# Memory-token transfers issued by GpSimd instead of SyncE, and one ScalarE step moved ahead, in a decoder-layer kernel

### What does this kernel compute?

```python
hn = rms_norm(h, attn_norm_g[l])
proj = hn @ w_in[l]
q_a, k_a, v_a, c_q, c_kv, k_r, q_m = jnp.split(proj, IN_SPLITS, axis=-1)
...
kv_m = (rms_norm(mem, mem_norm_g[l]) @ w_mem_kv[l]).reshape(b, m_len, 2, MEM_HEADS, MEM_HEAD_DIM)
k_m = rms_norm(kv_m[:, :, 0], mem_k_norm_g[l])
v_m = kv_m[:, :, 1]
y_m = memory_cross_attention(q_m, k_m, v_m)
h = h + jnp.concatenate([y_a, y_b, y_m], axis=-1) @ w_out[l]
fn = rms_norm(h, ffn_norm_g[l])
h = h + (jax.nn.silu(fn @ w_gate[l]) * (fn @ w_up[l])) @ w_down[l]
```

### Which lines change?

The eight `mem` entries leave SyncE's list, and GpSimd issues the same eight transfers, with the same waits, after its copies of the tokens of the core. In ScalarE's order `hi.xs.3.1` stands ahead of `x_hi.4` and `x_sq.4`.

```diff
-    x_sq.2 x_hi.2 hi.xs.1.1 hi.xs.2.0 x_hi.3 hi.xs.2.1 x_sq.3 hi.xs.3.0 x_hi.4 x_sq.4 hi.xs.3.1 hi.xs.4.0
+    x_sq.2 x_hi.2 hi.xs.1.1 hi.xs.2.0 x_hi.3 hi.xs.2.1 x_sq.3 hi.xs.3.0 hi.xs.3.1 x_hi.4 x_sq.4 hi.xs.4.0
...
-    cm.7 o1.1 gu0.0 uq.1 mem.2 uq.0 o0.2 m.7 mem.1 uv.0 o0.6 o0.5 o0.1 o1.3 o1.7 mem.3 gu0.1 mem.0 causal o0.0
-    m.1 o0.3 m.0 gu0.2 m.6 gu0.3 o0.7 gu0.4 m.2 o1.4 gu0.5 o0.4 m.3 mem.4 m.4 gu0.6 mem.5 gu0.7 mem.6 gu1.0 m.5
-    mem.7 o1.5 gu1.1 o1.6
+    cm.7 o1.1 gu0.0 uq.1 uq.0 o0.2 m.7 uv.0 o0.6 o0.5 o0.1 o1.3 o1.7 gu0.1 causal o0.0 m.1 o0.3 m.0 gu0.2 m.6
+    gu0.3 o0.7 gu0.4 m.2 o1.4 gu0.5 o0.4 m.3 m.4 gu0.6 gu0.7 gu1.0 m.5 o1.5 gu1.1 o1.6
...
-                elif kind == "mem":
-                    sp.wait_ge(slot_done, (LAST_X if i < MN else AT["m", i - MN]) + 1)
-                    sp.dma_start(mem_raw[:, mem_at(2 * i):mem_at(2 * i) + 2], dram["memT"][i]).then_inc(mem_in[i], 16)
...
+            for j in range(KC // 2):
+                pool.wait_ge(slot_done, (LAST_X if j < MN else AT["m", j - MN]) + 1)
+                G.dma_start(mem_raw[:, mem_at(2 * j):mem_at(2 * j) + 2], dram["memT"][j]).then_inc(mem_in[j], 16)
```

### What does the profiler show before the change?

One profiled execution on the slowest core, in us unless ns is written; L12 is line 12 of the kernel. 1 busy time (PEld: TensorE's weight loads), 2 busy tenths in 40 slices (PEclk: granted clock), 3 DMA queues, 4 the chain that ended last, 5 costly groups with the idle time before them and its releaser, 6 DMA issues.

```text
span 612.9 us, 7194 instructions; the slowest of 8 cores (606.8 to 612.9 us)
## 1 busy us (share of the span) xinstructions
PE 493.7 (81%) x2480; PEld 252.7 (41%) x2480; DVE 142.5 (23%) x269; ACT 124.2 (20%) x215; POOL 6.3 (1%) x29
## 2 busy tenths in 40 slices
PE   3969999998999998999999766666666766566567
PEld 2857754473368785433333222122121211134334
DVE  2635364665443564030000000000000000000000
ACT  4533423844443543120000000000000000000000
POOL 2000000000000000000000000000000000000000
PEclk9999999998999999699999999999999999999999
DMA  7998999999998898899999999999999999999997
GB/s 214 294 309 279 320 340 344 340 346 319 338 333 298 278 309 282 298 325 346 346 346 346 325 342 345 348 346 347 320 344 348 343 348 342 326 345 346 336 347 226
DMA packets 32577, 198.81 MB, mean 324 GB/s; under 512 B 4256, under 2 KB 5408, under 8 KB 10656
## 3 DMA queue, kind: packets, MB, share of 16 engines
q1 hardware_dynamic: 32400, 198.24, 95.8%
q10 hardware_dynamic: 144, 0.13, 0.1%
HBM read 197.83 MB, written 0.52 MB: 324 GB/s over the span
## 4 chain that ended last, share of the span: by engine, by line
PE 41%; SPq 40%; DMA 12%; issue 3%; ACT 2%; DVE 2%; DVEq 0%; ACTq 0%
SPq L579 38%; PE bank L782 15%; DMA raw<-w_gate_up 6%; PE bank L654 5%; PE bank L655 4%; PE bank L656 4%; DMA raw<-w_down 4%; DMA x_sb<-xT 3%; SPq L582 1%; PE bank L693 1%; PE bank L694 1%; PE bank L695 1%; PE bank L892 1%; PE bank L806 1%; PE bank L906 1%
## 5 line engine op out<-in xcount | busy, mean ns | idle before, releaser
L782 PE MATMUL bank<-raw,hg 128*64 128x512 f32 x704 | 161.9, 597 | 45.6 <-DMA raw<-w_gate_up 45.1
L782 PEld LDWEIGHTS bank<-raw,hg 128*64 128x64 f32 x704 | 50.2, 136 | 149.1 <-issue 149.0
L782 PE MATMUL bank<-raw,hid 128*64 128x512 f32 x176 | 42.8, 601 | 24.5 <-DMA raw<-w_down 23.5
L806 PE MATMUL bank<-raw,hid 128*64 128x256 f32 x352 | 44.6, 384 | 21.6 <-DMA raw<-w_down 21.2
L1362 DVE TENSOR_TENSOR w_lo<-raw,w_hi 128x1024 fp32r<-128x1024 f32 (+3 forms) x36 | 37.4, 1045 | 51.8 <-ACT w_hi L1050 51.7
L1159 ACT ACTIVATE lifted<-bank 128x512 f32<-128x512 f32 (+1 forms) x17 | 10.0, 591 | 187.7 <-PE bank L782 181.3
L654 PE MATMUL bank<-xg_hi,w_hi 128*128 128x512 f32 (+1 forms) x96 | 35.5, 370 | 15.3 <-DVE w_lo L1362 9.9
L806 PEld LDWEIGHTS bank<-raw,hid 128*64 128x64 f32 x352 | 28.4, 136 | 37.8 <-issue 32.2
L1050 ACT ACTIVATE w_hi<-raw 128x1024 fp32r<-128x1024 f32 (+3 forms) x36 | 33.3, 935 | 50.8 <-PE bank L722 28.4
L655 PE MATMUL bank<-xg_lo,w_hi 128*128 128x512 f32 (+1 forms) x96 | 35.0, 364 | 0.0
L656 PE MATMUL bank<-xg_hi,w_lo 128*128 128x512 f32 (+1 forms) x96 | 34.9, 364 | 0.0
(11 more groups left out here) (226 smaller groups left out, 486.6 us busy)
## 6 DMA issues: line engine op xcount, KB each, us to landing
raw<-w_gate_up SPq DMA_DIRECT2D x88, 1024.0 KB, 32.0
raw<-w_down SPq DMA_DIRECT2D x41, 1024.0 KB, 33.5
raw<-w_own SPq DMA_DIRECT2D x16, 1024.0 KB, 20.9
raw<-w_out SPq DMA_DIRECT2D x16, 1024.0 KB, 19.5
raw<-w_mem SPq DMA_DIRECT2D x8, 1024.0 KB, 13.8
raw<-w_x SPq DMA_DIRECT2D x7, 832.0 KB, 14.2
x_sb<-xT SPq DMA_DIRECT2D x7, 512.0 KB, 10.7
raw<-w_down SPq DMA_DIRECT2D x10, 256.0 KB, 21.7
```

Source lines behind the costliest of these rows:

```text
L782: last = mm(bank[BANK[name]][half * T:(half + 1) * T, 0:width], x[:, c], w[:, o:o + width], start=c == 2 * parts[0], stop=c == 2 * parts[- ...
L806: last = mm(bank[b][half * T:(half + 1) * T, LEFT], hid[:, c], w[:, o:o + BLK // 2], start=c == 0, stop=c == FB * BC - 1)
```

### How fast was the old version?

| what | us |
| --- | --- |
| median of three runs | 614.43 |
| the profiled execution, its own time | 614.65 |
| its span on the slowest core (core 5) | 612.9 |
| spans of the eight cores | 606.8 to 612.9 |
| TensorE busy | 493.7 |
| VectorE busy | 142.5 |
| ScalarE busy | 124.2 |
| GpSimd busy | 6.3 |

### Did it help?

New time over old: 1.006, so slower.

The changed kernel is slower. Its median is 618.67 us (six runs, 616.9 to 620.59), that of the kernel before in the same measurement 614.56 us (six runs). The ratio is 1.006, with a 95% interval of 1.0038 to 1.0082. The profiled execution of the changed kernel took 619.46 us, its slowest core (core 4) spans 617.9 us, and the eight cores span 610.6 to 617.9 us.

What follows compares the result with a forecast made beforehand. TensorE's freeing of places bounds loading until about 275 us, then saturated DMA at 347 GB/s. 4.7 us filled less about 4.3 us given back made 614.4 - 0.4 = 614.0 us, 8 times in 10 between 611.3 and 616.3 us.

Steps and rivals of the forecast that it cites:

- The sum: Whole kernel: 4.7 us of idle DMA filled, about 4.3 us of it given back, 614.4 - 0.4 = 614.0 us.
- The way to a slower time: Memory projection: GpSimd's transfers compete with weights or land late, TensorE waits some 2.5 us, about 617 us; chance of slower 0.22.
- The filled gaps: Around SyncE's last four removed waits: earlier loads fill 4.7 us of idle DMA, about 4.3 us given back later.
- two dry windows: Around the last four waits: 6.0 us each at DMA shares 0.58 and 0.64, 2.5 + 2.2 = 4.7 us idle.
- The waits that the change was to remove: SyncE's queue: 38.1 us of waits removed, 28.0 + 10.1, most of it covered.
- SyncE's wait at 97 us: First of the removed waits: DMA share around it is 1.00, nothing idled, so no gain there.
- The ScalarE step: Moved step in ScalarE's order: no visible change reaches the end, since 220 us of TensorE-limited work lie behind it.
- the working above: Before about 275 us: SyncE loads only into places TensorE has freed; bytes still to come then set the end.

### Why was the prediction wrong?

**What went wrong.** I forecast 614.0 us, no change that matters, with a range of 611.3 to 616.3 us. Measured were 618.67 us against 614.56 before, a ratio of 1.006 (1.0038 to 1.0082).

**The main cause.** The last of the eight token transfers, `mem.7`, lands too late for ScalarE. Issued by GpSimd it took 6.7 to 8.1 us over the eight cores, where SyncE's took 2.7 to 4.1, and it was issued 0.6 us later behind the same event (213.91 against 213.31 us for SyncE's load that waits for the same slot). ScalarE reaches the square of these tokens, stands for 3.6 us on the slowest core, and the weight split behind it in its order comes too late for TensorE. TensorE idles there for 2.7 us, and its granted clock, 1.00 before the gap, averages 0.62 over the next 4.5 us, which is another 1.7 us. The memory stage (from the first product of the attention just ahead of the memory projection to the first scaling of its keys just behind it) grew from 52.6 us to 57.1 us in the mean of the cores: 3.1 us of idle TensorE and 1.4 us of clock. With the square placed two weight splits later on ScalarE, the two additions that need it placed later on VectorE, and all else as in the changed kernel, the transfer still took 6.5 to 8.1 us, the stage was back at 52.6 us and the time 0.997 (0.995 to 0.999) of that before. With `mem.7` alone given back to SyncE the stage was at 52.6 us too and the ratio was 0.9964 (0.9934 to 0.9994).

**The step that failed.** The prediction held that the places freed after the last memory transfer come at the pace of TensorE, which is fully busy there and gets no faster, so that the bytes loaded by 275 us stay the same. It looks only at whether TensorE could get faster. The sum has no term for its getting slower, and the runs showed one of 4.5 us. The missing slack was to be read in the trace of before: `mem.7` was issued at 212.93 us and took 4.0 us, ScalarE's square of it started at 217.04, 0.1 us after the landing, and ScalarE then stood only 0.67 us ahead of the next weight split. The square came 3.6 us late, and the 2.7 us of idle TensorE are what this 0.67 us did not take up, within 0.3 us. As for the bytes: at the end of the stage they were the same (73.0 MB before, 73.1 after, means of the cores), but that end came 4.5 us later.

**The way to a slower time was seen, and sized too small.** I named it as the strongest rival: token transfers that compete or land late, 2.5 us of waiting, 617 us. The waiting was about right (2.7 us on the slowest core, 3.1 in the mean). Missing was the fall of the clock behind the gap, 1.7 us on the slowest core and 1.4 in the mean. The error was to give this the smaller chance (0.22) without comparing landing and use.

**The filled gaps are mostly given back, as forecast.** The two dry windows filled up (DMA share 0.58 to 1.00 and 0.64 to 0.99). I expected 4.3 of the 4.7 us to be given back later, because free places and not SyncE's list set the pace from 219 us on. With the square placed later, so that the late landing did no harm, each core had loaded 73.2 MB by the end of the stage, in the mean, where it was 73.0 MB before, and 73.0 MB with only the last transfer given back to SyncE; at 347 GB/s a difference of 0.2 MB is some 0.5 us of the 4.7. The time fell by more: it was 0.997 (0.995 to 0.999) of that before, 0.6 to 3.1 us of 616.42. Where the rest comes from is open. The ScalarE step, moved alone, took 0.9983 (0.9961 to 1.0005) of the time before, so a part of it may be that step's.

**The waits that the change was to remove.** I counted 38.1 us of SyncE's waits as removed. The 28.0 us of them behind the memory projection only changed their name: with its waits for places behind the same slots, SyncE stood 48.1 us before and 47.8 us after.

**SyncE's wait at 97 us costs nothing, as forecast.** The DMA share there was 1.00 before and is 1.01 after. **The ScalarE step shows no cost either**: moved alone it gave the ratio 0.9983 (0.9961 to 1.0005).

**Why the transfer is slow.** Before, `mem.7` stood ahead of three weight loads of 1 MB each in one queue. Those waits of SyncE which I counted as cost also kept the engines dry for it: in the 4.1 us from its issue to its landing they carried 152 GB/s. After the change they carry 348 GB/s in the 7 us from issue to landing, of which the token transfer's queue has 0.26 MB of 2.43. With the entry moved behind the three loads in SyncE's own list, and GpSimd left out, the transfer took 10.0 to 12.2 us and the kernel 1.0144 (1.0112 to 1.0176) of its time. With SyncE's waits put back and GpSimd still issuing, it took 7.2 to 9.9 us and the ratio was 1.0102 (1.0065 to 1.0139): the waits alone don't help when the place ahead of the loads is gone. With SyncE held until the tokens had landed, GpSimd's quickest transfer took 2.8 us. The Trainium skill, page "DMA: Bandwidth & Descriptors", section "Issuing engines are not separate DMA queues", says that transfers of the scalar, sync and GpSimd engines run on the same 16 DMA engines and interleave, and that another issuer saves only its issuing time. This case's runs agree in the main: on the slowest core of the last-named kernel the four transfers took 4.1 and 3.7 us at a DMA share of 0.16 and 0.55, and 7.8 and 5.8 us at 0.94 and 0.89, though three on other cores took 7.3 to 8.2 us beside lighter traffic. The traffic is not the whole of it. Where the DMA share was 0.91 or more from issue to landing, SyncE's token transfers took 3.9 to 5.9 us before (ten of the 32 that are the last four of each core, 4.7 in the mean) and GpSimd's took 6.7 to 8.8 us after (all 32, 7.7 in the mean), so GpSimd's queue went with some 3 us more at the same load. Open is what in it costs them, the way from GpSimd or the sharing of the engines with another queue: no run separates the two.

### What carries over to other kernels?

A queue is also an order. Before a small transfer that is needed soon is moved to another queue, compare its landing with the start of its first use; if they touch, as here at 0.1 us, there is nothing to pay for a lost place ahead of the bulk loads. And look at what stands behind that use on the engine: moving a step that may wait behind steps that TensorE needs now cost nothing here and took the whole loss away. A wait that holds back bulk loads may be what keeps the DMA engines free for the small one.

### What did the runs show that I had not expected?

- The time of the kernel follows the memory stage. It was longer by 4.5 us in the changed kernel, 6.4 with SyncE's waits put back and 9.5 with the last token transfer behind three loads, and the medians were higher than those of before by 4.1, 6.5 and 8.7 us. In the three kernels in which the stage kept its length (ScalarE step alone, square later, last transfer given back to SyncE) they were lower by 1.6, 1.9 and 3.2 us. Some 380 us of work lie behind the stage, most of it with full DMA engines, and absorb little of the delay. By the working above, a delay of TensorE delays the freeing of places, and so the loads.
- A gap of 2.7 us on TensorE cost 4.3 us on the slowest core, as the granted clock fell about when the matmuls had started again: 1.00 up to 224 us, 0.93 in the next microsecond, 0.50 from 225 to 228 us, and 0.87 in the one behind. On three other cores it stayed at 1.00 behind gaps of 2.5 to 3.1 us, so such a gap need not cost more than itself.
- The last token transfer, 256 KB, took 2.7 to 12.2 us over these kernels, by the queue that it was in and by the loads beside and ahead of it.
